# Four of the sixteen last weight pieces multiplied as they land, and two value pieces in places of their own

### What is the reference?

```python
def short_conv_mixer(xn, w_in, conv_w, conv_b, w_out):
    b_gate, c_gate, u, gate = jnp.split(xn @ w_in, 4, axis=-1)
    cu = c_gate * u
    y = lax.conv_general_dilated(cu, conv_w[:, None, :], window_strides=(1,),
                                 padding=[(CONV_WIDTH - 1, 0)],
                                 dimension_numbers=('NWC', 'WIO', 'NWC'),
                                 feature_group_count=SC_WIDTH) + conv_b
    return (b_gate * y * jax.nn.silu(gate)) @ w_out
...
x = x + y
```

### What was edited?

The last 512 output columns are no longer four quarters of a wide block but four native pieces `("o", 0, i)`, each with 16 contraction tiles by 128 outputs, multiplied in plain float32 with the unsplit activations `f`, onto an identity product that brings in the residual. Their result has features on the partitions; ScalarE copies it from PSUM, and it is stored in a second output `out_t`, which the host puts in its place. In the load order one native piece stands after every three wide pieces. The last one is loaded in two halves. `f` is kept in four arrays, one for each group, instead of one.

The value pieces 14 and 15 get places of their own in SBUF (`v_before`, `v_last`), and so hold no slot of the ring. Their first waits are for the native gates of the first layer (`ng_done`) and for its last wide gate half (`w_used`). The slots of the first two wide pieces of the first output projection come back into use before the three late slots open.

```diff
-LAST_SLOTS = 3
+LAST_SLOTS = 5
+SLOT_V14, SLOT_V15 = SLOTS + 3, SLOTS + 4
...
+WIDE_OUT = D // WIDE - 1
+W_END = W_OUT1 + WIDE_OUT
+OUT_NATIVES = ((0, 5), (1, 3), (2, 1))
+OUT_COPIES = ((1, 2), (2, 0), (2, 6))
...
-    late += [what for w in range(W_OUT1, W_END) for what in wide(w)]
+    pieces = [what for w in range(W_OUT1, W_END) for what in wide(w)]
+    for i in range(GROUP):
+        late += pieces[WIDE_OUT * i:WIDE_OUT * (i + 1)] + [("o", 0, i)]
...
-    order, released, free = [], 0, list(range(SLOTS))
-    for what in early + late:
-        if not free:
-            if order[released][0] == ("v", KT - 2, 0):
-                free += [SLOTS, SLOTS + 1]
-            free.append(order[released][1])
-            if order[released][0] == ("v", KT - 1, 0):
-                free.append(SLOTS + 2)
-            released += 1
-        order.append((what, free.pop(0)))
+    freed = [what for what in early[:-1] if what != ("v", KT - 2, 0)]
+    freed.insert(freed.index(("v", KT - 3, 0)), late[0])
+    freed.append(late[1])
+    opened = [SLOTS, SLOTS + 1, SLOTS + 2]
+
+    order, slot_of = [], {}
+    places = list(range(SLOTS)) + freed + opened + late[2:]
+    for what in early[:-1] + late:
+        if what == ("v", KT - 2, 0):
+            order.append((what, SLOT_V14))
+            continue
+        place = places.pop(0)
+        if place == ("v", KT - 3, 0):
+            order.append((early[-1], SLOT_V15))
+        slot_of[what] = place if isinstance(place, int) else slot_of[place]
+        order.append((what, slot_of[what]))
...
+                elif SLOT_OF[n] == SLOT_V14:
+                    sp.wait_ge(ng_done, GROUP * NATIVE_GATES)
+                elif SLOT_OF[n] == SLOT_V15:
+                    sp.wait_ge(w_used, HALVES * W_OUT0)
...
+            def out_copy(i):
+
+                act.wait_ge(out_t_done, i + 1)
...
+                nc.scalar.copy(out_sb[:, i, :], ps[:, BANKS_OUT_T[i], 0:OWN]).then_inc(out_t_copied, 1)
+
+            def out_store(i):
+                act.wait_ge(out_t_copied, i + 1)
+                act.dma_start(out_t[:, i, :], out_sb[:, i, :]).then_inc(stored, 16)
...
-            out_add(D // WIDE - 1)
+            out_add(WIDE_OUT - 1)
...
+            def out_native(i, k0=0, k1=KT):
+
+                to = ps[:, BANKS_OUT_T[i], 0:OWN]
+                weights = slot(("o", 0, i)).rearrange("p (k m) -> p k m", k=KT)
+                if k0 == 0:
+                    wait_landed(pe, ("o", 0, i))
+                    if i == 0:
+                        pe.wait_ge(low_added, STAGES * (D // WIDE))
+                        pe.wait_ge(conv_steps, CONV_OPS * (D // WIDE))
+                    nc.tensor.matmul(to, x1[0:OWN, OUT_COLUMNS + P * i:OUT_COLUMNS + P * (i + 1)], ident[0:OWN, 0:OWN], start=True, stop=False)
+                else:
+                    pe.wait_ge(end_landed, 16)
+                for kt in range(k0, k1):
+                    last = nc.tensor.matmul(to, weights[:, kt, :], f[kt // GROUP][:, kt % GROUP, :, :].rearrange("p a n -> p (a n)"),
+                                            start=False, stop=kt == KT - 1)
```

More of the change, by code:

```diff
@@ L83 @@
 W_OUT1 = W_IN1 + STAGES * (D // WIDE)
-W_END = W_OUT1 + D // WIDE
+WIDE_OUT = D // WIDE - 1
+W_END = W_OUT1 + WIDE_OUT
+OUT_COLUMNS = WIDE * WIDE_OUT
+OUT_NATIVES = ((0, 5), (1, 3), (2, 1))
+OUT_COPIES = ((1, 2), (2, 0), (2, 6))
 CONV_OPS = 3 * GROUP + 1
@@ L103 @@
 BANKS_NATIVE = (0, 1)
-BANKS_OUT1 = (6, 0, 1, 4)
+BANKS_OUT1 = (6, 0, 1)
+BANKS_OUT_T = (4, 5, 7, 3)
 BANK_BGT = 2
@@ L167, in added_part, with trunk @@
     return 2 if m == 0 else 1
-def trunk(nc, x_k, x_v, x_q, x_own, mask_in, params, w_wide, w_k, w_v, w_g, w_n, out):
+def trunk(nc, x_k, x_v, x_q, x_own, mask_in, params, w_wide, w_k, w_v, w_g, w_n, out, out_t):
     with ExitStack() as ctx:
@@ L186, in trunk @@
             x1_both = sb("x1_split", [P, KT, 2 * OWN], F32R, layer1)
-            f = sb("f", [P, GROUP, BLOCKS, BLOCK], F32, layer1)
+            f0 = sb("f0", [P, GROUP, BLOCKS, BLOCK], F32, layer1)
             x1 = sb("x1", [P, D], F32, layer1)
+        with ExitStack() as weighing:
+            v_last = sb("v_last", [P, PIECE], F32, weighing)
+            sb("f_place", [P, GROUP * OWN], F32, weighing)
+            v_before = sb("v_before", [P, PIECE], F32, weighing)
         with ExitStack() as scoring:
@@ L224, in trunk @@
             sq1 = sb("sq1", [P, WIDE], F32, second)
-            gate1 = sb("gate1", [P, WIDE], F32, second)
+            with ExitStack() as gating:
+                gate1 = sb("gate1", [P, WIDE], F32, gating)
+            f3 = sb("f3", [P, GROUP, BLOCKS, BLOCK], F32, second)
         sb("weighed", [P, 3 * ZS + HEADS * Q])
@@ L231, in trunk @@
             last_x = sb("last_x", [P, PIECE], F32, second)
+            with ExitStack() as ending:
+                out_sb = sb("out_transposed", [P, GROUP, OWN], F32, ending)
             cs = sb("c_scaled", [P, GROUP, Q], F32, second)
             cu = sb("cu", [P, GROUP, BLOCKS, SPAN], F32, second)
+            f1 = sb("f1", [P, GROUP, BLOCKS, BLOCK], F32, second)
         sb("streamed", [P, 3 * X_BUFFERS * SEQ])
@@ L242, in trunk @@
         small = sb("small", [P, 32])
+        f2 = sb("f2", [P, GROUP, BLOCKS, BLOCK])
+        f = (f0, f1, f2, f3)
         rs_own, rs_1, ssq = small[:, 0:1], small[:, 1:2], small[:, 2:3]
@@ L251, in trunk @@
         xk_landed = [sem(f"xk_landed{i}") for i in range(X_BUFFERS)]
-        own_landed, stored = sem("own_landed"), sem("stored")
+        own_landed, end_landed, stored = sem("own_landed"), sem("end_landed"), sem("stored")
+        out_t_done, out_t_copied = sem("out_t_done"), sem("out_t_copied")
         consts, filled = sem("consts"), sem("filled")
@@ L284, in slot @@
                 return ring[:, i, :]
-            return (last_a, last_x, last_u)[i - SLOTS][:, :]
+            return (last_a, last_x, last_u, v_before, v_last)[i - SLOTS][:, :]
         def wait_landed(engine, what):
@@ L334, in source @@
                 kind, g, i = what
+                if kind == "o":
+                    return w_n[STAGES * D // P + i]
                 return {"k": w_k, "g": w_g, "v": w_v}[kind][g] if kind in "kgv" else w_wide[g, i] if kind == "wide" else w_n[GROUP * g + i]
@@ L347, in _ @@
                     sp.wait_ge(u_done, KT)
-                sp.dma_start(slot(what), source(what)).then_inc(landed[SLOT_OF[n]], 16)
-            for m in range(D // WIDE):
+                if n < len(LOADS) - 1:
+                    sp.dma_start(slot(what), source(what)).then_inc(landed[SLOT_OF[n]], 16)
+                else:
+                    sp.dma_start(slot(what)[:, 0:PART], source(what)[:, 0:PART]).then_inc(landed[SLOT_OF[n]], 16)
+                    sp.dma_start(slot(what)[:, PART:PIECE], source(what)[:, PART:PIECE]).then_inc(end_landed, 16)
+            for m in range(WIDE_OUT):
                 sp.wait_ge(out_ready, m + 1)
@@ L354, in _ @@
                     sp.dma_start(out[rows, WIDE * m:WIDE * (m + 1)], x1[rows, WIDE * m:WIDE * (m + 1)]).then_inc(stored, 16)
-            sp.wait_ge(stored, 2 * (D // WIDE) * 16)
+            sp.wait_ge(stored, (2 * WIDE_OUT + GROUP) * 16)
         @block.gpsimd
@@ L533, in _ @@
                     x_load(KT + kt + 4)
-                if kt == 10:
-                    act.dma_start(x1[0:Q, :], x_own).then_inc(own_landed, 16)
                 if kt == KT - 1:
                     gate_silu(1)
+            act.wait_ge(v_done, KT - 1)
+            act.dma_start(x1[0:Q, :], x_own).then_inc(own_landed, 16)
             for c in range(len(CHUNKS)):
@@ L566, in f_high @@
                 act.wait_ge(conv_steps, CONV_OPS * (j + 1))
-                nc.scalar.copy(fs[:, GROUP * j:GROUP * (j + 1), 0:OWN].rearrange("p k (a n) -> p k a n", a=BLOCKS), f[:, :, :, :]).then_inc(f_hi, 1)
+                nc.scalar.copy(fs[:, GROUP * j:GROUP * (j + 1), 0:OWN].rearrange("p k (a n) -> p k a n", a=BLOCKS), f[j][:, :, :, :]).then_inc(f_hi, 1)
+            def out_copy(i):
+                act.wait_ge(out_t_done, i + 1)
+                if i == 0:
+                    act.wait_ge(c_ready, D // WIDE)
+                    act.wait_ge(cu_ready, D // WIDE)
+                nc.scalar.copy(out_sb[:, i, :], ps[:, BANKS_OUT_T[i], 0:OWN]).then_inc(out_t_copied, 1)
+            def out_store(i):
+                act.wait_ge(out_t_copied, i + 1)
+                act.dma_start(out_t[:, i, :], out_sb[:, i, :]).then_inc(stored, 16)
             for w in range(W_OUT0, W_END):
@@ L595, in _ @@
                         move_low(2 * D // WIDE + m, w - 1, BANKS_OUT1[m])
-            move_low(2 * D // WIDE + D // WIDE - 1, W_END - 1, BANKS_OUT1[-1])
+                    if w >= W_OUT1 and (w - W_OUT1, i) in OUT_COPIES:
+                        out_copy(OUT_COPIES.index((w - W_OUT1, i)))
+                    if w >= W_OUT1 and (w - W_OUT1, i - 1) in OUT_COPIES:
+                        out_store(OUT_COPIES.index((w - W_OUT1, i - 1)))
```

(41 more changed lines are left out.)

### What did one profiled run look like?

One profiled execution on the slowest core, in us unless ns is written; L12 is line 12 of the kernel. 1 busy time (PEld: TensorE's weight loads), 2 busy tenths in 40 slices (PEclk: granted clock), 3 DMA queues, 4 the chain that ended last, 5 costly groups with the idle time before them and its releaser, 6 DMA issues.

```text
span 646.5 us, 10273 instructions; the slowest of 8 cores (642.7 to 646.5 us)
## 1 busy us (share of the span) xinstructions
PE 624.3 (97%) x4374; PEld 553.7 (86%) x4374; DVE 351.8 (54%) x475; ACT 297.7 (46%) x376; POOL 1.2 (0%) x9
## 2 busy tenths in 40 slices
PE   6999999999999999999999999999999999999796
PEld 5655999999999999999999965689999999999553
DVE  3787443343554363333433389972665554654996
ACT  4665433333438172332332277853444444244584
POOL 0000000000000000000000000000000000000000
PEclk8899999999999999999999999999999999999699
DMA  8999999964578542777676599999999999999993
GB/s 238 323 341 332 335 321 334 328 226 164 186 238 269 189 155 96 222 229 227 213 228 212 173 309 336 340 338 340 328 334 341 338 331 340 333 338 333 341 336 123
DMA packets 28736, 178.66 MB, mean 276 GB/s; under 512 B 3404, under 2 KB 3532, under 8 KB 8140
## 3 DMA queue, kind: packets, MB, share of 16 engines
q1 hardware_dynamic: 23712, 168.90, 78.9%
q10 hardware_dynamic: 4980, 9.12, 4.6%
HBM read 177.48 MB, written 0.52 MB: 275 GB/s over the span
## 4 chain that ended last, share of the span: by engine, by line
PE 74%; DMA 19%; DVE 4%; ACT 2%; SPq 1%; issue 0%; DVEq 0%
DMA ring<-w_wide 19%; PE ps L1166 14%; PE ps L1059 11%; PE ps L957 11%; PE ps L1123 9%; PE ps L1032 8%; PE ps L1142 8%; PE ps L970 8%; DVE w_low L292 2%; PE ps L1089 2%; PE ps L1075 1%; ACT w_high L377 0%; ACT softplus_sb L428 0%; SPq L348 0%; DVE z_masked L670 0%; ACT softplus_sb L424 0%
## 5 line engine op out<-in xcount | busy, mean ns | idle before, releaser
L292 DVE TENSOR_TENSOR w_low<-ring,w_high 128x1024 fp32r<-128x1024 f32 x156 | 186.0, 1220 | 122.1 <-ACT w_high L377 121.7
L377 ACT CAST w_high<-ring 128x1024 fp32r<-128x1024 f32 x156 | 158.3, 1047 | 145.9 <-PE ps L957 49.9
L1166 PEld LDWEIGHTS ps<-x_gained,ring 128*128 128x128 f32 x768 | 89.1, 192 | 1.7
L1166 PE MATMUL ps<-x_gained,ring 128*128 128x72 f32 x768 | 88.3, 274 | 0.0
L1059 PE MATMUL ps<-qp,x_halves 128*128 128x288 f32 (+2 forms) x528 | 78.5, 297 | 0.0
L1142 PEld LDWEIGHTS ps<-u,ring 128*128 128x128 f32 x512 | 68.6, 191 | 3.0
L1059 PEld LDWEIGHTS ps<-qp,x_halves 128*128 128x128 f32 x528 | 69.2, 190 | 0.0
L1142 PE MATMUL ps<-u,ring 128*128 128x72 f32 x512 | 66.9, 266 | 0.0
L1123 PE MATMUL ps<-a,x_halves 128*128 128x180 f32 (+5 forms) x432 | 63.3, 303 | 0.0
L1032 PE MATMUL ps<-q_scaled,ring 128*128 128x72 f32 x512 | 62.9, 271 | 0.1
L1032 PEld LDWEIGHTS ps<-q_scaled,ring 128*128 128x128 f32 x512 | 61.9, 192 | 0.4 <-issue 0.3
(11 more groups left out here) (132 smaller groups left out, 669.2 us busy)
## 6 DMA issues: line engine op xcount, KB each, us to landing
ring<-w_wide SPq DMA_DIRECT2D x78, 1024.0 KB, 25.5
ring<-w_n SPq DMA_DIRECT2D x24, 1024.0 KB, 23.0
ring<-w_k SPq DMA_DIRECT2D x16, 1024.0 KB, 37.3
ring<-w_v SPq DMA_DIRECT2D x16, 1024.0 KB, 7.3
ring<-w_g SPq DMA_DIRECT2D x8, 1024.0 KB, 8.4
last_x<-w_wide SPq DMA_DIRECT2D x6, 1024.0 KB, 27.1
x_raw<-x_k ACTq DMA_DIRECT2D x16, 256.0 KB, 9.4
x_raw<-x_v ACTq DMA_DIRECT2D x16, 256.0 KB, 4.9
```

The lines of the kernel that those rows point to most:

```text
L292: return engine.tensor_tensor(wl[:, n % SPLITS, :], raw_part(w, i), wh[:, n % SPLITS, :].bitcast(F32), ALU.subtract)
L377: nc.scalar.copy(wh[:, n % SPLITS, :], raw_part(w, i)).then_inc(w_hi, 1)
L1166: last = nc.tensor.matmul(ps[:, BANKS_NATIVE[stage % STAGES], Q * i:Q * (i + 1)], weights[:, kt, :], x1g[:, kt, :], start=kt == 0, stop=kt ...
```

### How long did it take before?

| | before |
|---|---|
| time, median of 3 runs | 644.55 us |
| the profiled execution: its time, its span | 648.22 us, 646.5 us |
| TensorE matmul busy | 624.3 us (97%) |
| VectorE busy | 351.8 us (54%) |
| ScalarE busy | 297.7 us (46%) |
| moved from and to HBM | 178.66 MB, mean 276 GB/s |
| chain of waits that ended last | PE 74%, DMA 19%, DVE 4%, ACT 2% |

### What happened to the run time?

The kernel needs nearly the same time, 0.27% more.

The changed kernel takes 646.48 us, the median of 10 runs (646.02 to 647.52), against 644.87 us for the kernel before, measured beside it: a ratio of 1.0027, with a 95% interval of 1.0019 to 1.0036. It is slower by 0.27%. The profiled execution of the changed kernel took 646.61 us with a span of 644.8 us; in all ten the time is 1.7 to 1.8 us over the longest span. The profiled execution of the kernel before (648.22 us, span 646.5 us) was 3.4 us above that kernel's median; the span that goes with the median is 643.1 us. In that execution the chains of waits of six cores (0, 2, 3, 5, 6 and 7, spans of 644.7 to 646.5 us) come over a transfer of weights, those of cores 1 and 4 (643.3 and 642.7 us) over VectorE.

A forecast was written before the change was run, and what follows sets the result against it. The weight stream was taken as the bound, its last weight landing near 627 us, with TensorE's floor at 632 us; a tail near 3 us gives a span of 635 to 636 us. Predicted time 633.5 us, range 630 to 639.

The forecast's parts named there:

- Three more weight pieces loaded by the start of the second layer: At the last value pieces the stream stands still for want of slots; new places allow three more pieces, 9.3 us.
- The stream alone sets the end of the kernel before: Kernel end: set by the stream's last standstill, bytes and tail; the last weight lands near 627 instead of 636.5 us.
- The base of the saving: Whole kernel: the span falls from 646.5 to 635 to 636 us, and the time is predicted at 633.5 us.
- The saving of 11 us: Whole span: ends at 635 to 636 instead of 646.5 us, some 11 us less.
- The forecast's span of 635.5 us: End of the kernel: the span was forecast to end at 635 to 636 us.
- VectorE loses eight halves and then keeps up: VectorE, 18.6 of 20 us busy before the change, loses eight halves and should just keep up.
- TensorE's floor of 37 us after 595 us: After the input stages: twelve wide pieces at 1.9 and four native at 3.5 us, ending at 632 instead of 642 us.
- The clock: Output projection: might stay at its lower level as VectorE and TensorE take turns, stretching TensorE's 37 us by half.
- the way to slower: Value piece 15 asked for late and a low clock in the output projection: about 650 us; chance of slower 0.04.
- the sag to 0.74: Output projection before the change: TensorE starves, busy 16.7 of 20 us, and its clock sags to 0.74.
- The tail after the last product: Kernel end: 4.5 us before the change, loses two additions and is near 3 us.

### Why was the prediction wrong?

The main cause of the slowdown: the native pieces move the end of the kernel from the weight stream and VectorE onto TensorE, and TensorE runs at half clock for some 14 us there, on about half of the cores (worked out for core 4 from the clock of its four stretches from 600 to 616 us: 0.71, 0.50, 0.50 and 0.58). Within one execution two cores with the same work end at 638.6 and 644.8 us, by whether the granted clock stayed at 1.00 or was 0.50 from 604 to 612 us. The other experiments ran on a second chip. With nothing added but dummy products in TensorE's waits ahead of that stretch, no core of two profiled executions fell to half clock there, and the time went from 648.0 to 644.6 us. The same device in the kernel before brought nothing (ratio 1.0016 to the kernel before). Four native pieces put on the kernel before with its old load order made it slower (1.0018); the new places alone made it faster (0.9963). An estimate for the first chip: in its ten runs the cores that fell only shortly or not at all ended at 640.4 us at the latest, which would be a time of 642.2 us, 2.7 us under the kernel before instead of 1.6 over it.

Point by point:

- Three more weight pieces loaded by the start of the second layer, 9.3 us of stream: right. By 620 us the cores had moved 2.9 MB more than before in the mean, 2.8 pieces, and on core 4 the last weight lands near 625 us.
- The stream alone sets the end of the kernel before, so that what it gains the kernel gains: the step that failed first. The stream did set it on the core that was read, and on six of eight in that execution, but VectorE stood close behind. On cores 1 and 4, at 643.3 and 642.7 us, VectorE's low parts are the chain from 603 us on, eight of 9.1 us and two additions for a full block. Freeing the stream alone, with the new places and no native pieces, was therefore worth 2.4 us on the second chip and not 9: all eight cores were then bound by VectorE.
- The base of the saving: wrong by 3.7 us. The saving of 11 us was taken from the slowest core of an execution that took 3.4 us more than the median, and the time from the median. The forecast's span of 635.5 us goes with a time of 637.2, not 633.5; the span that fits 644.87 us is 643.1, not 646.5.
- VectorE loses eight halves and then keeps up: right. It is idle for 11.0 us between 594 and 643 us on core 4, waiting for ScalarE, which waits for TensorE.
- TensorE's floor of 37 us after 595 us, with an end at 632: mis-sized by 4.5 us even at full clock. On core 1 the input stages end at 593.5 us, 1.5 us sooner than counted, and TensorE ends at 636.5. A native output piece takes 3.71 us and its residual product 0.36, 4.07 us and not 3.5, 2.3 us for four. Three wide pieces take 5.82 us, 0.1 more than counted, 0.5 us for twelve. Some 3 us lie ahead of the first native piece and were put at nothing: TensorE waits 0.25, 1.54 and 0.67 us for VectorE, which has the last part of the convolution and low parts to do, and transposes for 0.46 us.
- The clock, put at nothing in the sum: the largest miss, 6.25 us. The forecast named it as the way to slower, with 4 chances in 100. It saw the sag to 0.74 in the window from 600 to 620 us, took it for a symptom of a starving engine, and left it out of the likeliest case, as though TensorE would be fed. The waits that come before the fall are for VectorE and its convolution, not for the stream, and the change leaves them in place. In the kernel before the fall is hidden behind the stream or VectorE; in the changed one core 4 ends 6.25 us after core 1. The forecast's own price for this way, 37 us stretched by half, was 18.5 us, which on 633.5 gives 652 and not 650 us; the half clock lasted 13.7 us and cost a third of that. The Trainium skill ("TensorE: Matmul & The Clock Gate", section "HAM oscillation — how this bites in real kernels") says that a wait for data between bursts of matmuls can send TensorE back to half clock, so that the next burst starts slow. The trace of core 4 agrees: after 1.8 us without a product between 596 and 600 us, the next native piece took 7.02 us instead of 3.71. On core 1, after the same waits, it took 3.71, so here the waits make the fall possible and not certain.
- The tail after the last product, 3 us: 2.1 measured on core 4, from the end of the products at 642.7 us over the copy (0.21 us) and the store to 644.8 us.

The sum for the profiled execution on the first chip: a forecast of 633.5 us, 3.7 for the wrong base, 4.5 for TensorE's work and waits, 6.25 for the clock, less 0.9 for the shorter tail and 0.5 that the forecast's span of 635.5 had over 632 and 3, is 646.6 us, as measured.

What stays open: on the second chip the changed kernel is 0.17% faster than the kernel before, on the first 0.27% slower. The kernel before is 4.3 us slower on the second chip, the changed one 1.6 us. That fits a stream that weighs more on the kernel before there, as the profile of that kernel with dummy products suggests, where the chains of all eight cores come over weight transfers; but the plain kernel before has no trace there, and the parts were not run apart on the first chip. So the slowdown itself was seen on the first chip only, and that the clock turns a gain into a loss there rests on the cores' spans. Nor is it known why two cores with the same waits part ways in the clock.

### What carries over to other kernels?

Read the chain of waits on several cores before naming the bound, and take the saving and the base from the same execution; a core above the median may be bound by another engine than the rest. Ask how far behind the bound the next one stands, for no more than that is gained. When a change moves work onto TensorE, look at the granted clock in the rows before and ask what hides its falls: a fall that costs nothing while another engine is the bound is paid in full once TensorE is. A wait of one or two microseconds just ahead of such work, like the 1.55 us here, may be worth filling, if only with products that nobody reads, and the gain ends where the next bound begins.

### What did the runs show of the hardware?

In the changed kernel a fall of the clock was either long or short: in the ten runs the cores' spans fell in two groups, 637.8 to 640.4 and 643.1 to 645.8 us, with none between. In the profiled execution cores 2, 3 and 7 also fell, but shortly: their clock is 0.90 to 0.96 from 596 to 600 us, 0.62 to 0.67 from 600 to 604 us, which makes some 3.4 us at the lower level, and whole from 604 us on. They belong to the lower group. On core 4 the fall outlasted 8 us in which TensorE was busy without a gap. Nine dummy products, 2.4 us of TensorE in waits that end anyway, kept all eight cores at 1.00 from 596 to 614 us in the profiles of both runs.

The two chips differ by 0.7% on the kernel before (644.87 and 649.12 us), and by 0.25% on the changed one (646.48 and 648.11 us). A difference of a quarter per cent between two kernels changed its sign with the chip.
